# Hybrid diffusion step: key factors of the recurrence for all tokens in the projection stage, exclusive sums as a shifted view

**Trace summary.** The page is one execution under the profiler, slowest core; times in us unless marked ns, Lnnn a source line. Parts: engine busy times, 40 slices in busy tenths (PEclk is TensorE's granted clock), DMA queues, the critical chain, the costliest instruction groups (busy, mean ns, idle before and its releaser), DMA issues.

```text
span 2814.8 us, 55569 instructions
## 1 busy us (share of the span) xinstructions
PE 2560.2 (91%) x23386; PEld 1358.0 (48%) x23386; DVE 785.1 (28%) x2120; ACT 636.5 (23%) x1408; POOL 231.4 (8%) x436
## 2 busy tenths in 40 slices
PE   6968899899879999999998788998995999999998
PEld 3557776486423333333354677754853333333333
DVE  1255532152320111111134555412414011011112
ACT  3223332462301001101033232234612111100100
POOL 0022210030000000000000222100200000000000
PEclk9979999999979999999999889998998999999999
DMA  5112214102269888888531122141031889988884
GB/s 235 60 33 90 92 49 127 44 6 86 102 228 396 335 334 340 332 332 328 233 152 60 47 92 80 39 118 49 2 150 39 308 337 366 365 336 335 334 324 167
DMA packets 131821, 526.42 MB, mean 187 GB/s; under 512 B 11136, under 2 KB 15744, under 8 KB 121024
## 3 DMA queue, kind: packets, MB, share of 16 engines
q1 hardware_dynamic: 127968, 511.05, 47.7%
q0 software_dynamic: 3680, 12.85, 1.4%
HBM read 513.11 MB, written 10.75 MB: 186 GB/s over the span
## 4 chain that ended last, share of the span: by engine, by line
PE 79%; DVE 10%; SPq 3%; DMA 3%; issue 2%; ACT 1%; POOL 1%; DVEq 0%; POOLq 0%
PE psum L1165 24%; PE psum L1176 12%; PE psum L797 6%; PE psum L1097 5%; PE psum L1215 4%; PE psum L996 4%; PE psum L1061 3%; PE psum L895 3%; PE psum L1040 2%; SPq L397 2%; PE psum L1218 1%; PE psum L831 1%; PE psum L1073 1%; DVE arena L1373 1%; PE psum L885 1%
## 5 line engine op out<-in xcount | busy, mean ns | idle before, releaser
L1165 PE MATMUL psum<-arena 128*32 128x512 f32 x6144 | 700.1, 596 | 1.7 <-ACT arena L691 1.7
L1165 PEld LDWEIGHTS psum<-arena 128*32 128x32 f32 x6144 | 200.1, 111 | 455.4 <-issue 453.6
L1176 PE MATMUL psum<-arena 128*32 128x512 f32 x3072 | 364.9, 592 | 0.0
L1572 DVE TENSOR_TENSOR arena<-arena,psum 128x1024 f32<-128x1024 f32 x16 | 19.5, 1221 | 935.3 <-PE psum L1176 935.3
L1176 PEld LDWEIGHTS psum<-arena 128*32 128x32 f32 x3072 | 100.4, 110 | 229.4 <-issue 229.4
L996 PE MATMUL psum<-hT,stream 128*128 128x512 f32 (+1 forms) x640 | 176.2, 434 | 2.5 <-DMA stream<-in_w_in 2.5
L797 PE MATMUL psum<-hT,stream 128*128 128x128 f32 (+1 forms) x576 | 161.8, 442 | 4.0 <-ACT hT L552 4.0
L1097 PE MATMUL psum<-mixT,stream 128*128 128x128 f32 (+1 forms) x512 | 141.6, 435 | 0.0
L996 PEld LDWEIGHTS psum<-hT,stream 128*128 128x128 f32 x640 | 98.2, 191 | 79.4 <-issue 76.5
L1581 DVE SCALAR_TENSOR_TENSOR xT<-psum,mod,xT 128x512 f32<-128x512 f32 x128 | 95.5, 746 | 140.0 <-PE psum L1218 140.0
L1215 PE MATMUL psum<-arena 64*128 64x512 f32 x512 | 129.4, 620 | 3.6 <-issue 3.6
(11 more groups left out here) (261 smaller groups left out, 3061.8 us busy)
## 6 DMA issues: line engine op xcount, KB each, us to landing
arena<-in_w_gate SPq DMA_DIRECT2D x128, 1024.0 KB, 6.6
arena<-in_w_up SPq DMA_DIRECT2D x128, 1024.0 KB, 7.9
arena<-in_w_down SPq DMA_DIRECT2D x128, 1024.0 KB, 8.9
stream<-in_ada_w SPq DMA_DIRECT2D x32, 1024.0 KB, 4.8
stream<-in_w_in SPq DMA_DIRECT2D x24, 1024.0 KB, 4.9
arena<-in_ada_w SPq DMA_DIRECT2D x16, 1024.0 KB, 13.4
stream<-in_w_out SPq DMA_DIRECT2D x8, 1024.0 KB, 5.1
hrows<-mixT SPq DMA_DIRECT2D x10, 512.0 KB, 2.6
```

Source lines behind the costliest of these rows:

```text
L1165: mm(bank(y + e)[64 * f + 32 * i:64 * f + 32 * i + 32, :], x(k, e, i), ring[:, slots[e], kk, 512 * f:512 * f + 512], start=k == 0, stop=k ...
L1176: last = mm(bank(y_c)[32 * g:32 * g + 32, :], x_c(k, e), ring[:, slots[e], kk, 512 * f:512 * f + 512], start=k == 0, stop=k == KD - 1)
```

**Timings so far.**

| what | value |
|---|---|
| time, median of 3 runs (lowest to highest) | 2817.96 us (2810.36 to 2821.2) |
| profiled execution: time, span | 2816.76 us, 2814.8 us |
| TensorE busy | 2560.2 us (91%) |
| VectorE busy | 785.1 us (28%) |
| ScalarE busy | 636.5 us (23%) |
| GpSimd busy | 231.4 us (8%) |
| chain that ended last | TensorE 79%, VectorE 10% |

**Reference program.**

```python
def rwkv_step(s, inp):
    decay, kk, kka, k, v, r = inp
    sa = jnp.einsum('dbhvk,dbhk->dbhv', s, -kk)
    s = s * decay[..., None, :] + sa[..., None] * kka[..., None, :] + v[..., None] * k[..., None, :]
    return s, jnp.einsum('dbhvk,dbhk->dbhv', s, r)
def rwkv_mix(u, s0, p):
    ...
    decay = jnp.exp(-jnp.exp(w))
    a = jax.nn.sigmoid(p['rw_a0'] + jnp.einsum('bldr,drc->bldc', al, p['rw_a2']))
    ...
    kd = (k[:, :, None] * (1.0 + (a - 1.0) * p['rw_k_a'])).reshape(b, l, 2, *hd)
    ...
    xs = (orient(decay.reshape(b, l, 2, *hd)), orient(both(kk)), orient(both(kk) * a.reshape(b, l, 2, *hd)),
          orient(kd), orient(both(v)), orient(both(r)))
    s_fin, o = lax.scan(rwkv_step, s0.astype(F32), xs)
    ...
    bonus = jnp.einsum('blhn,bldhn,hn->blh', r, kd, p['rw_r_k'])[..., None] * v
```

**Modification.** The factors of the keys, k (1 + (a - 1) k_a), are computed for all 640 tokens and both directions into a new tile kdT after the log decays are scaled, ahead of the wait for the key norms' sums. The products of kk and a are made for all tokens of a direction at its first tile, in place of a. The inclusive sums get one column more, with a zero at the left, so that the exclusive sums are the same array one column to the left; the exponential of the exclusive and that of the inclusive sums become views of one. The bonus adds the two halves of kdT. The count of VectorE's own steps falls from 244 to 199 a layer.

```diff
--- before.py
+++ after.py
@@ -211,7 +211,7 @@
 
 
         mu_c = small[:, 8:17]
-        one_ka, two_ka = small[:, 17:19], small[:, 19:21]
+        one_ka = small[:, 17:19]
         naq8, swq8 = small[:, 21:22], small[:, 22:23]
         neg_sink = small[:, 24:30]
 
@@ -228,8 +228,8 @@
 
         scr = carve(at, 2, TOK)
         at = [rw_common]
-        Wc, Wm, Ec = (carve(at, 2, P) for _ in range(3))
-        eR, eA, eB = (carve(at, 2, P) for _ in range(3))
+        Wc, Wm, eW = (carve(at, 2, P + 1) for _ in range(3))
+        eB = carve(at, 2, P)
         Stmp = carve(at, 2, HD)
 
         class Unit:
@@ -248,6 +248,7 @@
 
         UNIT = [Unit(b) for b in range(2)]
         state = carve(at, 4, 2, HD)
+        kdT = carve(at, 2, 2, TOK)
         rw_end = at[0]
 
 
@@ -605,12 +606,10 @@
                     mm_base = l * INCS[f"rw_mm{c}"] + n * (INCS[f"rw_mm{c}"] // NT)
                     if step == "sums":
                         act.wait_ge(sem[f"rw_sums{b}"], l * INCS[f"rw_sums{b}"] + n + 1)
-                        A(g.e12[:, n % 2, 0, :].unsqueeze(2), Wc[:, :, 63:64], ACT.Exp)
-                        A(g.e12[:, n % 2, 1, :].unsqueeze(2), Wm[:, :, P - 1:P], ACT.Exp)
-                        for dst, src, sign in (((eR, Wm, 1.0), (eB, Wm, -1.0), (eA, Ec, 1.0)) if b == 0 else
-                                               ((eR, Ec, -1.0), (eB, Ec, 1.0), (eA, Wm, -1.0))):
-                            i = A(dst[:, :, :], src[:, :, :], ACT.Exp, scale=sign)
-                        i.then_inc(sem[f"rw_exp{b}"], 1)
+                        A(g.e12[:, n % 2, 0, :].unsqueeze(2), Wc[:, :, 64:65], ACT.Exp)
+                        A(g.e12[:, n % 2, 1, :].unsqueeze(2), Wm[:, :, P:P + 1], ACT.Exp)
+                        A(eW[:, :, :], Wm[:, :, :], ACT.Exp, scale=1.0 - 2.0 * b)
+                        A(eB[:, :, :], Wm[:, :, 1 - b:P + 1 - b], ACT.Exp, scale=2.0 * b - 1.0).then_inc(sem[f"rw_exp{b}"], 1)
                     elif step == "T":
                         act.wait_ge(sem[f"rw_mm{c}"], mm_base + RW_MM["T"])
                         nc.scalar.copy(g.BKVt[:, :, P * p:P * p + P].rearrange("p j (h t) -> p h j t", h=2),
@@ -1281,7 +1280,6 @@
                 v(V.tensor_tensor(mu_c, PV("mu0", 0, 9), PV("mu1", 0, 9), ALU.add))
                 v(V.tensor_scalar(mu_c, mu_c, -1.0, 1.0, ALU.mult, ALU.add))
                 v(V.tensor_scalar(one_ka, PV("k_a", 0, 2), -1.0, 1.0, ALU.mult, ALU.add))
-                v(V.tensor_scalar(two_ka, one_ka, 2.0, None, ALU.mult))
                 v(V.tensor_scalar(naq8, PV("na_q"), 0.125, None, ALU.mult))
                 v(V.tensor_scalar(swq8, PV("sw_q"), 0.125, None, ALU.mult))
                 v(V.tensor_scalar(neg_sink, PV("sink", 0, 6), -1.0, None, ALU.mult))
@@ -1322,6 +1320,10 @@
                     shift(q)
                 dve.wait_ge(sem["rw_le"], l * INCS["rw_le"] + 8)
                 v(V.tensor_scalar(ldT[:, :, :, :], ldT[:, :, :, :], DECAY, None, ALU.mult))
+                for d in range(2):
+                    for p in range(2):
+                        v(V.tensor_scalar(kdT[:, d, p, :], aT[:, d, p, :], PV("k_a", p), one_ka[:, p:p + 1], ALU.mult, ALU.add))
+                    v(V.tensor_tensor(kdT[:, d, :, :], kdT[:, d, :, :], kT[:, :, :], ALU.mult))
                 dve.wait_ge(sem["kk_mm"], l * INCS["kk_mm"] + 2)
                 for p in range(2):
                     out("rw_kk_m", V.tensor_scalar(scr[:, p, :], bank(4 + 2 * p, 2)[:, 0:TOK], 1e-24, None, ALU.max))
@@ -1329,6 +1331,8 @@
                 dve.wait_ge(sem["rw_kk_s"], l * INCS["rw_kk_s"] + 2)
                 v(V.scalar_tensor_tensor(kkT[:, :, :], kkT[:, :, :], 2.0 ** 10, scr[:, :, :], ALU.mult, ALU.mult))
                 dve.wait_ge(sem["lora_mm"], l * INCS["lora_mm"] + 10)
+
+                v(V.memset(Wc[:, :, 0:1], 0.0))
 
                 def incoming(b, p, n):
                     g = UNIT[b]
@@ -1346,20 +1350,18 @@
                             for q in range(2):
                                 v(V.tensor_copy(gT[:, q, :], bank(4 + 2 * q, 2)[:, 0:TOK]))
                         for q in range(2):
-                            v(V.tensor_tensor_scan(Wc[:, q, :], ones, ldT[:, b, q, T], 0.0, ALU.mult, ALU.add))
-                        v(V.tensor_tensor(Wm[:, :, :], Wc[:, :, :], Wc[:, :, 63:64].to_broadcast([P, 2, P]), ALU.subtract))
-                        out(f"rw_sums{b}", V.tensor_tensor(Ec[:, :, :], Wm[:, :, :], ldT[:, b, :, T], ALU.subtract))
+                            v(V.tensor_tensor_scan(Wc[:, q, 1:P + 1], ones, ldT[:, b, q, T], 0.0, ALU.mult, ALU.add))
+                        out(f"rw_sums{b}", V.tensor_tensor(Wm[:, :, :], Wc[:, :, :], Wc[:, :, 64:65].to_broadcast([P, 2, P + 1]), ALU.subtract))
                     elif step == "products":
-                        for q in range(2):
-                            v(V.tensor_scalar(g.BK[:, 1, q, :], aT[:, b, q, T], PV("k_a", q), one_ka[:, q:q + 1], ALU.mult, ALU.add))
-                        v(V.tensor_tensor(g.BK[:, 1, :, :], g.BK[:, 1, :, :], kT[:, :, T], ALU.mult))
-                        v(V.tensor_tensor(g.BK[:, 0, :, :], kkT[:, :, T], aT[:, b, :, T], ALU.mult))
+                        if n == 0:
+                            v(V.tensor_tensor(aT[:, b, :, :], aT[:, b, :, :], kkT[:, :, :], ALU.mult))
                     elif step == "factors":
                         dve.wait_ge(sem[f"rw_exp{b}"], l * INCS[f"rw_exp{b}"] + n + 1)
-                        v(V.scalar_tensor_tensor(g.AR[:, n % 2, :, 0, :], kkT[:, :, T], -1.0, eA[:, :, :], ALU.mult, ALU.mult))
-                        v(V.tensor_tensor(g.AR[:, n % 2, :, 1, :], rT[:, :, T], eR[:, :, :], ALU.mult))
-                        v(V.tensor_tensor(g.BK[:, 0, :, :], g.BK[:, 0, :, :], eB[:, :, :], ALU.mult))
-                        out(f"rw_in{b}", V.tensor_tensor(g.BK[:, 1, :, :], g.BK[:, 1, :, :], eB[:, :, :], ALU.mult))
+                        upto, ahead = eW[:, :, 1 - b:P + 1 - b], eW[:, :, b:P + b]
+                        v(V.scalar_tensor_tensor(g.AR[:, n % 2, :, 0, :], kkT[:, :, T], -1.0, ahead, ALU.mult, ALU.mult))
+                        v(V.tensor_tensor(g.AR[:, n % 2, :, 1, :], rT[:, :, T], upto, ALU.mult))
+                        v(V.tensor_tensor(g.BK[:, 0, :, :], aT[:, b, :, T], eB[:, :, :], ALU.mult))
+                        out(f"rw_in{b}", V.tensor_tensor(g.BK[:, 1, :, :], kdT[:, b, :, T], eB[:, :, :], ALU.mult))
                         if n == 0:
                             dve.wait_ge(sem["state_in"], l * INCS["state_in"] + 16)
                             for q in range(2):
@@ -1409,10 +1411,7 @@
 
                 values_in(0, 2)
 
-                v(V.tensor_tensor(aT[:, 0, :, :], aT[:, 0, :, :], aT[:, 1, :, :], ALU.add))
-                for p in range(2):
-                    v(V.tensor_scalar(aT[:, 0, p, :], aT[:, 0, p, :], PV("k_a", p), two_ka[:, p:p + 1], ALU.mult, ALU.add))
-                v(V.tensor_tensor(kT[:, :, :], kT[:, :, :], aT[:, 0, :, :], ALU.mult))
+                v(V.tensor_tensor(kT[:, :, :], kdT[:, 0, :, :], kdT[:, 1, :, :], ALU.add))
                 v(V.tensor_tensor(kT[:, :, :], kT[:, :, :], rT[:, :, :], ALU.mult))
                 v(V.tensor_scalar(kT[:, 0, :], kT[:, 0, :], PV("r_k", 0), None, ALU.mult))
                 out("rw_bonus", V.tensor_scalar(kT[:, 1, :], kT[:, 1, :], PV("r_k", 1), None, ALU.mult))
```

More of the change, by code:

```diff
@@ L117 @@
 N_ATT = 3 * 4 + 3 * 4 + 3 + 3
-VEC_STEPS = 244
+VEC_STEPS = 199
 RW_MM = {"S": 2, "T": 4, "F": 6}
```

**Outcome.** The changed kernel took 2785.54 us (median of 4 runs, 2782.85 to 2788.81); beside it the kernel before took 2818.65 us. The profiled execution took 2784.61 us, with a span of 2782.8 us.

A forecast was written before the change was run, and what follows sets the result against it. No engine was held full: TensorE's four chains of small matmuls wait on VectorE's program order. (-11 + 3.7) x 2 = -15 us gave 2804 us, range 2792 to 2815 us.

The forecast's parts named there:

- the recurrence's term: In each layer's recurrence: 14 us of VectorE work off the path, partly closed by TensorE's own work, counted as -11 us.
- the chain of waits: Recurrence: products of eight later tile-and-direction pairs on the path, 1.55 us each, four subtractions of 0.44; 14 us a layer.
- a risk on the slow side: Recurrence gives 2 us a layer, later start with lower granted clock brings 2824 us; slower by over 0.5%: chance 0.07.
- The later start: Projection stage: 5.4 us more VectorE work delays the recurrence about 5 us, 1.3 won back; net +3.7 us a layer.
- The bonus: After the recurrence: VectorE's shorter bonus is hidden behind TensorE's value products and gains nothing.
- The subtraction for the exclusive sums: Recurrence: one VectorE subtraction of about 0.44 us per pair, removed, on the path for four of eight pairs a layer.

**Why the prediction was wrong: the recurrence gained over half again as much, because the granted clock rose too.**

The forecast was 2804 us (2792 to 2815), by -11 us in each recurrence, +3.7 us at each start and nothing at the bonus. The measured median was 2785.54 us against 2818.65 us of the kernel before.

**The main cause.** Taking work out of the recurrence freed VectorE for 16 us a layer, and the recurrences became 17.5 and 20.8 us shorter, more than all the VectorE time taken away. About 8.5 us of each is waiting that TensorE no longer does (idle 29.5 and 29.8 us before, 21.1 and 21.2 after). The other 9.1 and 12.2 us are the same matmuls run faster: the granted clock of the recurrences rose from 0.92 and 0.91 to 0.96, and the time at the lower of its two levels (1.2 for 2.4 GHz) fell from 39 and 46 us to 18.5 us. In the changed kernel neither comes without VectorE's freed time: with the removed work put back as operations that nobody reads, the idle time (29.1 and 29.5 us), the clock (0.92 and 0.88) and the lengths (240.5 and 248.3 us) all came back, and the kernel took 2832.65 us, against 2816.48 us of the kernel before.

**That the clock is a cause, not a companion,** is shown by the kernel before with four unread matmuls ahead of TensorE's waits for the masks: nothing was taken from any engine, the granted clock rose to 0.97 and the time fell from 2817.67 to 2801.01 us. With eight of them the clock rose as well, but they cost more than they gave (2824.95 us). In the kernel before, the granted clock is 0.58 from 200 to 210 us, after a wait of 2.07 us for VectorE's masks, and twelve matmuls that take 0.89 us elsewhere take 1.55 us there. The Trainium skill says of this, in "TensorE: Matmul & The Clock Gate" (Part 1): "the default state is throttled, and activity releases the throttle." The traces agree, in that the clock fell after the wait and rose with the unread matmuls. Measured here is 0.45 us of length for each us at the half clock, fitted between layers of one kernel (pairs that lie far enough apart give 0.33 to 0.47): once that is taken off, the recurrences with VectorE's work and no extra matmuls are 223 us long and those without it 213 to 215 us. The same page of the Trainium skill (Terms) prices time at the half clock at half of itself, by (1 - K/N), near what is measured.

**The step that failed** is the size of the recurrence's term, -11 us a layer, where -17.5 and -20.8 us were measured. It was made from the chain of waits (14 us of VectorE's operations on it, some of it closed by TensorE's own work) and so held only the waiting. As waiting even 11 was too much: 8.5. The clock stood in the forecast only as a risk on the slow side; that shorter waits pay back at the clock had no place in the sum, although the window read for it showed 0.84 granted in 100 us.

**The tiles' places** were missed too, and it is with them that the time falls below the range. The smaller scratch tiles moved all tiles of the units by 506 words, and GpSimd's masks went from 466 to 424 ns. With the units moved back, the rest of the change kept, the kernel took 2796.6 us, inside the range that was given. There the recurrences were 12.8 and 13.2 us shorter than before: 8.3 and 8.5 us of waiting, and 4.5 and 4.7 us at the clock. That this is near 11 is partly luck: the waiting was counted too high, and the clock, which was not counted, made up for it. So of the gain of 33 us some 11 come with the places (2796.6 for 2785.54 us, not measured beside each other), and again through the clock: TensorE's idle time stayed at 21 us, and its busy time was 4.6 and 7.5 us lower at the new places. The places give nothing by themselves: with VectorE's work put back and the new places kept the recurrences were as long as before or longer. At a third set of places, 16 words on, the masks were as fast (425 ns) and the time was 2792.16 us: one layer as good as the change's, the other 3.5 us longer. How much of the 11 us belongs to faster operations and how much to chance, by where the last half-clock stretches fall, is not settled; nor is which of the moved tiles makes them faster.

**What was right.** The later start: 4.1 and 4.0 us were measured for 3.7, by the road that was foretold (5.4 us of key factors on VectorE ahead of the maximum in the key norm; the logarithm behind it at 142.99 for 138.68 us, and ScalarE's scaling of the last projected chunk, which follows in its order, at 146.75 for 143.02 us). The bonus: VectorE's shorter work there moved nothing (1128.7 for 1128.8 us from the end of the first recurrence to the next layer's last projection).

**What was counted and not seen.** The subtraction for the exclusive sums was on the chain four times a layer and was counted with 1.8 us. With the key factors and the products of kk and a alone, the sums left as before, the kernel took 2797.95 us, and with the whole change at the same places 2796.6 us: a difference within the spread of the runs. TensorE's idle time (21.0 and 20.9 us with the sums as before, 21.2 and 21.3 with the whole change) doesn't show that part at all.

**What to carry to other kernels.**

Where many short dependent matmuls leave TensorE at a mean granted clock below 1, count a removed wait twice: once as idle time, and once more as matmuls that no longer run at the half clock. Here that second part lay between 0.3 and 1.4 us for each us of waiting, by layer and by the places of the tiles, so give it a wide range. Read both from one window of the trace, the busy time of the same matmuls beside the idle time, before and after. And when a change resizes scratch tiles, put the old offsets back in one run before you credit the algebra with all of the gain.

**What the runs showed of the hardware that was not expected.**

- Four unread matmuls at each of 38 waits made the kernel 0.64% faster (0.9918 to 0.9953 of the time before); the granted clock of the recurrences was 0.97 for 0.92 and 0.91.
- Two layers of the same program in one execution differed by 7.8 us (240.5 and 248.3 us) with equal work and idle times of 29.1 and 29.5 us; time at the half clock was 39.1 and 57.0 us.
- A GpSimd operation of 128x128 took 466 ns at one set of offsets, and 424 and 425 ns at sets 506 and 490 words lower; its other operand is a constant whose tile the change doesn't touch. VectorE's busy time in the same recurrences was 111.1 and 110.8 us at the first set, and 109.7 and 109.8 us at the second.
